# Delta-rule loads issued by the projection, into the space of its dead activations

### What does this kernel compute?

```python
h = rmsnorm(x, ln_in_w) @ w_in
qkv, z_g, b_g, a_g, cq, ckv, kr, z_m = split(h)
qkv, new_conv = causal_short_conv(qkv, conv_buf, w_conv)      # 4 taps, then SiLU
q, k, v = split(qkv); q, k = l2norm(q), l2norm(k)
o_g, new_ssm = gated_delta_rule(q, k, v, g, beta, ssm0)       # S_t = e^g S + beta k (v - e^g S^T k)^T
o_g = rmsnorm(o_g, gdn_norm_w) * silu(z_g)
qm = rmsnorm(cq, q_norm_w) @ w_q_up                           # the "pairs": two heads at a time
o_m = latent_attention(qm, rmsnorm(ckv, kv_norm_w), rope(kr)) * silu(z_m)
y = x + concat(o_g, o_m) @ w_out                              # then a final rmsnorm
```

### What does the change do?

A class `Landing` holds one tile of SBUF, placed where the projection's `hn_hi` lies, with the delta rule's `kv`, `X`, `pc`, `aI`, `aT`, `R`, `o` and its constants as parts of it, and the semaphores of their loads. `project` now issues the loads of the first keys, the constants, the compressed queries, the four pairs of weights, the second keys and the first values. Those loads go out of `delta_rule`'s SyncE program; the load of `prod` stays there.

```diff
+LANDING = 15 * HEADS * P + 5 * P + 24
+class Landing:
+    def __init__(self, space):
+        with ExitStack() as passing:
+            self.place = Space(s.nc, passing, "land").sb("place", [P, LANDING])
...
+    def load(self, eng, d, c, name):
+        w, arrived = {"k": (0, self.k_in), "v": (1, self.v_in)}[name]
+        eng.dma_start(self.kv[:, c % 3, HEADS * w:HEADS * w + HEADS], d[name].rearrange("f p n -> p f n")[:, :, P * c:P * c + P]).then_inc(arrived[c % 3], 16)
+    def load_consts(self, eng, a):
+        for dst, src in ((self.upper, "upper"), (self.lower, "lower"), (self.neg, "neg"), (self.level, "level"), (self.onehot, "onehot"), (self.member, "member")):
+            eng.dma_start(dst, a[src]).then_inc(self.consts_in, 16)
+    def load_pair(self, eng, a, j):
+        for dst, src in zip(self.pair_weights[j], ("w_nope", "w_rope")):
+            eng.dma_start(dst, a[src][j]).then_inc(self.pair_in[j], 16)

 project, SyncE:
             for t in range(FRONT + ASIDE + 1, N):
+                if t == N - 1:
+                    PE.wait(sp, whole[-1], "p0")
+                    PE.wait(sp, len(whole) - 1, "p1")
+                    stored_upto(sp, last_of("k"))
+                    landing.load(sp, d, 0, "k")
+                    landing.load_consts(sp, a)
                 for u in range(2):
                     load_w(t, u)
+            sp.dma_start(landing.cq, d["cq"].rearrange("k p n -> p k n")).then_inc(landing.cq_in, 16)
+            landing.load_pair(sp, a, 0)
+            landing.load(sp, d, 1, "k")
+            for j in range(1, HEAD_PAIRS):
+                landing.load_pair(sp, a, j)
+            stored_upto(sp, last_of("v"))
+            landing.load(sp, d, 0, "v")
             POOL.wait(sp, len(conv) - 1, "tails")
             sp.dma_start(out["conv"], tails[:]).then_inc(tails_out, 16)
             sp.wait_ge(tails_out, 16)

 delta_rule, SyncE:
-            load(0, "k")
-            for dst, src in ((upper, "upper"), (lower, "lower"), (neg, "neg"), (level, "level"), (onehot, "onehot"), (member, "member")):
-                sp.dma_start(dst[:], a[src]).then_inc(consts_in, 16)
-            sp.dma_start(cq, d["cq"].rearrange("k p n -> p k n")).then_inc(cq_in, 16)
-            pair_in_place(0)
-            load(1, "k")
             sp.dma_start(prod[:], a["preset"][:, None, :].to_broadcast([P, HEADS, WIDE])).then_inc(preset_in, 16)
-            pair_in_place(1)
-            pair_in_place(2)
-            pair_in_place(3)
             def load_rest():
-                load(0, "v")
                 sp.dma_start(S_in[:], a["ssm"].rearrange("h k v -> k h v")).then_inc(state_in, 16)
```

More of the change, by code:

```diff
@@ L117, in wait @@
             eng.wait_ge(self.of[name].sem, self.of[name].at(c, name))
+LANDING = 15 * HEADS * P + 5 * P + 24
+class Landing:
+    def __init__(self, space):
+        s = space
+        with ExitStack() as passing:
+            self.place = Space(s.nc, passing, "land").sb("place", [P, LANDING])
+        flat, at = self.place[:], 0
+        part = {}
+        for name, n in (("kv", 6 * HEADS * P), ("X", HEADS * P), ("pc", HEADS * P), ("aI", HEADS * P), ("aT", 2 * HEADS * P), ("R", 2 * HEADS * P), ("o", 2 * HEADS * P),
+                        ("lower", P), ("neg", P), ("upper", P), ("level", 2 * P), ("onehot", 16), ("member", 8)):
+            part[name] = flat[:, at:at + n]
+            at += n
+        assert at == LANDING
+        heads = lambda t: t.rearrange("p (h n) -> p h n", n=P)
+        twice = lambda t: t.rearrange("p (u h n) -> p u h n", u=2, n=P)
+        self.kv = part["kv"].rearrange("p (u f n) -> p u f n", u=3, n=P)
+        self.X, self.pc, self.aI = (heads(part[n]) for n in ("X", "pc", "aI"))
+        self.aT, self.R, self.o = (twice(part[n]) for n in ("aT", "R", "o"))
+        self.level = part["level"].rearrange("p (k n) -> p k n", k=2)
+        self.lower, self.neg, self.upper, self.onehot, self.member = (part[n] for n in ("lower", "neg", "upper", "onehot", "member"))
+        self.cq = self.aI.rearrange("p h n -> p (h n)")[:, 0:C_TILES * OWN].rearrange("p (k n) -> p k n", n=OWN)
+        self.pair_weights = [(self.aT[:, 0], self.aT[:, 1, 0:C_TILES]), (self.o[:, 0], self.o[:, 1, 0:C_TILES]),
+                             (self.R[:, 0], self.R[:, 1, 0:C_TILES]), (self.X, self.pc[:, 0:C_TILES])]
+        self.k_in, self.v_in = ([s.sem(f"{n}_in{u}") for u in range(3)] for n in "kv")
+        self.consts_in, self.cq_in = s.sem("consts_in"), s.sem("cq_in")
+        self.pair_in = [s.sem(f"pair{j}_in") for j in range(HEAD_PAIRS)]
+    def load(self, eng, d, c, name):
[7 more added lines that the diff above has]
+            eng.dma_start(dst, a[src][j]).then_inc(self.pair_in[j], 16)
@@ L143, with project @@
 FIRST_COLUMN = {"q": 0, "k": HEADS * P, "v": 2 * HEADS * P, "zg": Z_G0, "cq": CQ0, "ckv": CKV0, "zm": Z_M0}
-def project(nc, a, d, par, ident, out, stored, g_all, g_hi, g_lo, beta, eg, egl, edl, eg_in, egl_in):
+def project(nc, a, d, par, ident, out, landing, stored, g_all, g_hi, g_lo, beta, eg, egl, edl, eg_in, egl_in):
     tiles = ORDER
@@ L248, in project, with stored_upto @@
         W_AFTER = {0: (0, 1), 1: (2,), 4: (3,), 5: (4,), 6: (5,)}
+        last_of = lambda name: max(t for t in range(N) if kind(t) == name)
+        def stored_upto(eng, t):
+            for u in range(2):
+                eng.wait_ge(stored[u], 16 * len(range(u, t + 1, 2)))
         @block.sync
@@ L581, in own_columns, with delta_rule @@
     return first, P * c + first - OWN0, P - first
-def delta_rule(nc, a, d, par, ident, out, mix, early, projected, g_all, g_hi, g_lo, beta, eg, egl, edl, eg_in, egl_in):
+def delta_rule(nc, a, d, par, ident, out, mix, landing, early, projected, g_all, g_hi, g_lo, beta, eg, egl, edl, eg_in, egl_in):
     with ExitStack() as ctx:
@@ L589, in delta_rule @@
         full = [P, HEADS, P]
-        kv = s.sb("kv", [P, 3, 2 * HEADS, P])
+        kv, X, pc, aI, aT, R, o = landing.kv, landing.X, landing.pc, landing.aI, landing.aT, landing.R, landing.o
+        cq, pair_weights = landing.cq, landing.pair_weights
+        lower, neg, upper, level, onehot, member = landing.lower, landing.neg, landing.upper, landing.level, landing.onehot, landing.member
+        k_in, v_in, cq_in, pair_in, consts_in = landing.k_in, landing.v_in, landing.cq_in, landing.pair_in, landing.consts_in
         q = s.sb("q", [P, OWN_CHUNKS, HEADS, P])
@@ L594, in delta_rule @@
         gm_hi, gm_lo = (s.sb(n, full, F32R) for n in ("gm_hi", "gm_lo"))
-        X, pc, C4, C5, aI, y, Sd = (
-            s.sb(n, full) for n in ("X", "pc", "C4", "C5", "aI", "y", "Sd"))
-        dL, lmat, Y, aT, R, o = (s.sb(n, [P, 2, HEADS, P]) for n in ("dL", "lmat", "Y", "aT", "R", "o"))
+        C4, C5, y, Sd = (s.sb(n, full) for n in ("C4", "C5", "y", "Sd"))
+        dL, lmat, Y = (s.sb(n, [P, 2, HEADS, P]) for n in ("dL", "lmat", "Y"))
         kd = s.sb("kd", [P, 3, HEADS, P])
@@ L604, in delta_rule @@
         S, S_in = (s.sb(n, [P, HEADS, P]) for n in ("S", "S_in"))
-        cq = aI[:].rearrange("p h n -> p (h n)")[:, 0:C_TILES * OWN].rearrange("p (k n) -> p k n", n=OWN)
         spare = y[:].rearrange("p h n -> p (h n)")
         sq_q, rstd_q = spare[:, 0:C_TILES * OWN].rearrange("p (k n) -> p k n", n=OWN), spare[:, C_TILES * OWN:(C_TILES + 1) * OWN]
-        pair_weights = [(aT[:, 0], aT[:, 1, 0:C_TILES]), (o[:, 0], o[:, 1, 0:C_TILES]), (R[:, 0], R[:, 1, 0:C_TILES]), (X[:], pc[:, 0:C_TILES])]
         pairs = [f"pair{j}" for j in range(HEAD_PAIRS)]
-        lower, neg, upper = (s.sb(n, [P, P]) for n in ("lower", "neg", "upper"))
         upper_r, ident_r, neg_r = (s.sb(n, [P, P], F32R) for n in ("upper_r", "ident_r", "neg_r"))
-        level = s.sb("level", [P, 2, P])
-        onehot = s.sb("onehot", [P, BASE])
-        member = s.sb("member", [P, NB])
         mhalf = s.sb("mhalf", [P, 2 * HEADS])
@@ L642, in delta_rule @@
         POOL = Ledger(s, "pool", early=["gmh", "gml", "rs"], queries=["square", "sum01", "sum23", "sum"], solve=["C4", "C5"], decayed=["Sd"]).more(FIRST_OWN, outs=["orms"]).more(CHUNKS - 1, entry=["SI", "Sd0", "SdI"])
-        consts_in, preset_in, state_in, set_up, rounded, ones_set = (s.sem(n) for n in ("consts_in", "preset_in", "state_in", "set_up", "rounded", "ones_set"))
-        k_in, v_in = ([s.sem(f"{n}_in{u}") for u in range(3)] for n in "kv")
-        cq_in, pair_in = s.sem("cq_in"), [s.sem(f"{n}_in") for n in pairs]
+        preset_in, state_in, set_up, rounded, ones_set = (s.sem(n) for n in ("preset_in", "state_in", "set_up", "rounded", "ones_set"))
         q_in, q_zero, gate_in, ssm_out = (s.sem(n) for n in ("q_in", "q_zero", "gate_in", "ssm_out"))
@@ L691, in load @@
                 for name in names:
[L692 to L697, removed]
-            load(0, "k")
-            for dst, src in ((upper, "upper"), (lower, "lower"), (neg, "neg"), (level, "level"), (onehot, "onehot"), (member, "member")):
-                sp.dma_start(dst[:], a[src]).then_inc(consts_in, 16)
```

(14 more changed lines are left out.)

### What does the profiler show before the change?

The page is one execution under the profiler, slowest core; times in us unless marked ns, Lnnn a source line. Parts: engine busy times, 40 slices in busy tenths (PEclk is TensorE's granted clock), DMA queues, the critical chain, the costliest instruction groups (busy, mean ns, idle before and its releaser), DMA issues. The chain is left out here.

```text
span 1142.6 us, 15698 instructions; the slowest of 8 cores (1118.7 to 1142.6 us)
## 1 busy us (share of the span) xinstructions
PE 1032.7 (90%) x6284; PEld 902.9 (79%) x6284; DVE 492.0 (43%) x996; ACT 315.3 (28%) x777; POOL 186.3 (16%) x117
## 2 busy tenths in 40 slices
PE   5989999999999999999977588999996679999995
PEld 4757888888888888888867588888895568877995
DVE  6865123344443333233313566667766832222012
ACT  5731021211111111111015255556543512221000
POOL 4630000000000000000005444444403510000000
PEclk9989999999999999999997799999998789999887
DMA  7438433343344443433367744532102740000961
GB/s 228 115 103 211 122 95 95 95 134 95 101 123 121 111 140 106 131 97 95 95 158 194 155 95 106 156 90 76 41 1 64 170 168 1 1 1 23 315 216 39
DMA packets 75367, 128.02 MB, mean 112 GB/s; under 512 B 17792, under 2 KB 50624, under 8 KB 72992
## 3 DMA queue, kind: packets, MB, share of 16 engines
q1 hardware_dynamic: 63680, 114.04, 36.7%
q10 hardware_dynamic: 11616, 12.99, 3.2%
HBM read 110.71 MB, written 15.20 MB: 110 GB/s over the span
## 5 line engine op out<-in xcount | busy, mean ns | idle before, releaser
L495 PE MATMUL proj_acc<-proj_hn_hi,proj_w_hi 128*128 128x512 f32 (+1 forms) x672 | 265.6, 395 | 21.0 <-DVE proj_w_lo L385 13.3
L495 PE MATMUL proj_acc<-proj_hn_lo,proj_w_hi 128*128 128x512 f32 (+1 forms) x672 | 263.3, 392 | 0.0
L495 PE MATMUL proj_acc<-proj_hn_hi,proj_w_lo 128*128 128x512 f32 (+1 forms) x672 | 263.2, 392 | 0.0
L385 DVE TENSOR_TENSOR proj_w_lo<-proj_w_raw,proj_w_hi 128x512 fp32r<-128x512 f32 (+1 forms) x84 | 70.7, 853 | 242.2 <-ACT proj_w_hi L328 242.2
L495 PEld LDWEIGHTS proj_acc<-proj_hn_hi,proj_w_hi 128*128 128x128 f32 (+1 forms) x672 | 125.5, 187 | 51.2 <-issue 15.3
L495 PEld LDWEIGHTS proj_acc<-proj_hn_hi,proj_w_lo 128*128 128x128 f32 (+1 forms) x672 | 125.6, 187 | 28.3 <-issue 0.7
L495 PEld LDWEIGHTS proj_acc<-proj_hn_lo,proj_w_hi 128*128 128x128 f32 (+1 forms) x672 | 125.6, 187 | 27.2 <-issue 0.6
L328 ACT CAST proj_w_hi<-proj_w_raw 128x512 fp32r<-128x512 f32 (+1 forms) x84 | 50.2, 610 | 266.9 <-PE proj_acc L495 205.2
L539 PE MATMUL proj_acc<-proj_hn_own,proj_w_raw 128*128 128x133 f32 (+1 forms) x832 | 98.3, 278 | 3.5 <-DMA proj_w_raw<-in_w_tiles 3.5
L539 PEld LDWEIGHTS proj_acc<-proj_hn_own,proj_w_raw 128*128 128x128 f32 x832 | 97.5, 190 | 5.0 <-issue 3.7
L311 POOL COPY proj_tails<-proj_region 128x3 f32<-128x3 f32 x24 | 4.5, 186 | 491.4 <-DVE proj_region L418 491.4
(11 more groups left out here) (290 smaller groups left out, 1523.8 us busy)
## 6 DMA issues: line engine op xcount, KB each, us to landing
proj_w_raw<-in_w_tiles SPq DMA_DIRECT2D x96, 512.0 KB, 8.5
mixo_ring<-in_w_out_tiles SPq DMA_DIRECT2D x14, 1024.0 KB, 6.8
proj_region<-in_xT SPq DMA_DIRECT2D x16, 512.0 KB, 4.0
gdn_Lrep<-scratch_blocks SPq DMA_DIRECT2D x16, 512.0 KB
scratch_k<-proj_act_out ACTq DMA_DIRECT2D x8, 512.0 KB, 8.4
scratch_v<-proj_act_out ACTq DMA_DIRECT2D x8, 512.0 KB, 7.4
gdn_kv<-scratch_k SPq DMA_DIRECT2D x8, 512.0 KB, 6.8
gdn_kv<-scratch_v SPq DMA_DIRECT2D x8, 512.0 KB, 8.9
```

The costliest lines, as they stand in the source:

```text
L385: DVE.done(dve.tensor_tensor(w_lo[:, i % SPLIT, :, 0:n], raw_quarter(t, q)[:, :, 0:n], w_hi[:, i % SPLIT, :, 0:n].bitcast(F32), ALU.subtract),
L495: last = pe.matmul(acc_of(t, c)[0:n, :], w[:, i, k % QK, 0:n], h[:, k, cut(c)], start=(k == 0 and j == 0), stop=(k == KT - 1 and j == 2))
```

### How fast was the old version?

| | us |
|---|---|
| median of 2 runs (1146.91 to 1149.19) | 1148.05 |
| the profiled execution's own time | 1144.36 |
| its span, core 0, the slowest | 1142.6 |
| spans of the eight cores | 1118.7 to 1142.6 |
| busy: PE / DVE / ACT / POOL | 1032.7 / 492.0 / 315.3 / 186.3 |

### Faster or slower?

The edit cost 1.5% of the run time.

| | before | after |
|---|---|---|
| median of the timed runs, us | 1146.56 | 1163.3 |
| ratio, with its 95% interval | | 1.0146 (1.0117 to 1.0175) |
| span of the profiled core, us | 1142.6 | 1157.9 |
| spans of the eight cores, us | 1118.7 to 1142.6 | 1133.6 to 1157.9 |

The kernel became 1.46% slower, about 17 us (13.4 to 20.1 us by the interval). 1156 us had been forecast, with 1141 to 1166 us as the range. Disturbed runs are left out of the ratio, not of the medians.

What follows compares the result with a forecast made beforehand. The prediction took the boundary all engines wait at, held by SyncE's last small store, as the bound: 17 us later, less 9 us of saved waits, gave +8 us, from 1148 to 1156 us; range 1141 to 1166 us.

Steps and rivals of the forecast that it cites:

- The store queues behind the loads: End of projection, SyncE's queue: the convolution tails' store, issued last, stands behind 5.33 MB of early loads, landing near 613.5 us.
- The rival: SyncE's queue: packets interleave, the small store does not queue, boundary only about 3 us later, 1142 us; no separate chance.
- The boundary 17 us later: Between projection and delta rule: 5.33 MB at 249 GB/s, 21.4 us, moves the boundary from 596.6 to about 614 us.
- the forecast's own slower case: Early loads: all eight cores reading at once slows them, boundary still later, up to 1168 us; no separate chance.
- The late last weight tile "hides under this": End of projection: 0.85 MB put before the last weight tile delays it at most 3.4 us, hidden under the later boundary.
- 5.8 us come back ahead of the first product: Start of delta rule: waits for first keys and constants vanish, so the first decayed product is built about 5.8 us sooner.
- 3 us come back in the way through DRAM: Delta rule: the first decayed product's bounce through DRAM no longer stands behind three pairs of weights, estimated 3 us saved.
- The sum: Whole kernel: +17 us at the boundary less 9 us back gives +8 us, from 1148 to 1156 us.

### Why was the prediction right, and where its sizes were off?

**Main cause.** The change lets SyncE issue 5.33 MB of loads before the store of the convolution tails, and SyncE waits for this 36 KB store before it leaves the projection. The two stages are divided by a boundary that all engines wait at, so all of them wait for the loads. The boundary moved from 595.2 to 616.1 us (mean of the cores). In a run of the changed kernel with nothing but the store put ahead of the loads it came at 603.5 us, and the kernel, 1.46% slower with the change, was at 0.9992 of its old time (0.9944 to 1.004). The other 8 us have a second cause, what the early loads do to the end of the projection itself: its last weight tile comes late, its last stores land slowly (a median of 9.1 us against 3.2 on core 0), and even with the store put ahead SyncE is issuing loads until 602.1 us (mean). They cancel the gain of 5.8 us behind the boundary.

**The store queues behind the loads: held.** The forecast had it land near 613.5 us on core 0; it landed at 613.4 us. That the two agree so closely is luck, as core 0 had the smallest delay of the eight. The rival, in which packets interleave and a small store overtakes, gave 1142 us and fell: SyncE's queue waited 11.2 us for this store, and putting it ahead of the loads brought the boundary back by 12.6 us. The Trainium skill, "DMA: Bandwidth & Descriptors", section "Queues, rings and completion order", has each DMA engine consume the descriptors of a ring in ring order; the trace agrees, 12.5 us to land for 36 KB issued when 261 GB/s were moving (core 0, 600 to 610 us).

**The boundary 17 us later: right for core 0 (17.3), too small for the mean (20.9).** The term was 5.33 MB at 249 GB/s, 21.4 us, a rate read on core 0 alone. Over the eight cores the store landed 25.0 us later, 213 GB/s. The step that was mis-sized is this rate. Between 580 and 590 us the eight cores of the kernel before moved 201 to 257 GB/s, 231 in the mean (at shares from 0.72 to 0.97), which would have given 23.1 us; with the change they moved 211, 230 and 249 in the means of the three windows from 580 to 610 us. About 2 us stay open. That eight cores load at once may be a reason, as the forecast's own slower case had it (up to 1168 us, beyond its range of 1166), but no run loads on fewer.

**The late last weight tile "hides under this": held for the change as it was made, but what it hid was more than forecast.** At most 3.4 us had been given to this tile, by the bytes put ahead of it (0.86 MB by their sizes, where the forecast had 0.85). SyncE ended its issue 5.9 us later (586.8 against 580.9 us, means), and it then took 11.9 us to land against 9.8; the six small loads of constants alone had kept SyncE busy issuing from 577.7 to 585.6 us on core 0. The last own tile left PSUM 8.1 us late, and on six of the eight cores it waited for TensorE, which had waited for these weights. But the weights aren't the only limit. With the keys and constants moved behind them the tile stayed at 602.3 us, and in the kernel before, with only 3.15 MB of loads that nothing uses added behind the last weight tile, it was at 601.9 (594.1 without them). In both it waited on all eight cores for the stores of earlier own tiles: VectorE's waits for such stores came to 18.0 us on core 0 with the change, 9.5 before. The prediction had no term for slower stores. The Trainium skill, "DMA: Bandwidth & Descriptors", section "Issuing engines are not separate DMA queues", says that DMAs of different issuing engines run on the same 16 engines and interleave; the trace agrees: on core 0 ScalarE's 66.5 KB stores took a median of 9.1 us to land with SyncE's added loads, 3.2 us without.

**5.8 us come back ahead of the first product: held.** From boundary to first product the cores took 19.1 us before and 13.3 after.

**3 us come back in the way through DRAM: missed in the mean.** From first product to first solved row it was 14.0 us before and 13.2 after. The 9.7 us of wait that the estimate rested on were read on core 0, which was the extreme: this way took 16.3 us there, 16.1 on one other core and 12.5 to 14.0 on the other six. On core 0 the change did save 4.0 us. That loads behind the boundary can be in the way is shown by a kernel in which the keys and the constants alone were loaded early and all the rest, the pairs among it, behind the boundary: 16.8 us. That it is the pairs wasn't shown apart.

**The sum.** +8 us was forecast, +14.3 us stood at the first solved row: 3.9 us more at the boundary, 2.4 us less back (6.6 where about 9 had been forecast, from 5.8 and 3). The timed ratio gives +17 us (13.4 to 20.1). So the queueing and the sign were right, the forecast size was about half of the measured one, and the time of 1163.3 us lies less than 3 us below the top of the range. What separates 14 from 17 us wasn't settled; it is of the size of the spread between executions. A lasting effect of the idle gap on TensorE's clock isn't needed: the granted clock of core 0 was 0.50 (its lower level, 1.2 GHz) from 610 to 620 us after and 0.50 from 600 to 610 before, the same ramp only later, and the distance from the first solved row to the end hardly changed (502.5 us before, 501.8 after, means).

### What carries over to other kernels?

Where a queue is consumed in order, a wait for its last, smallest transfer is a wait for every byte in front of it: before loads are hoisted across a boundary, list which completions the boundary waits for, and put those transfers ahead. Then count the bytes against the idle DMA time that is really there: here the DMA engines of core 0 were already busy at a share of 0.97 from 580 to 590 us in the kernel before (0.72 to 0.97 over the cores), and only the last few microseconds ahead of the boundary were free, far too little for 5.33 MB. Look too at what already stands at the end of that queue: the last weight tile and the small stores of the stage that is ending. A gain of 5.8 us in waits behind the boundary was paid with a boundary 8 us later even in the best order tried. Fewer bytes alone did not help where they stood ahead of the last weight tile: with the keys and constants alone, 0.86 MB, the boundary was still 6.7 us late. Those few bytes behind the weights and behind the small store weren't tried, and are the next thing to try.

### What did the runs show of the hardware?

- Loads slow the stores of another issuing engine: with four pairs (3.15 MB) added to SyncE's queue, the chain of tiles that waits for ScalarE's 66.5 KB stores ended 7.8 us later (mean of the cores), and such a store took a median of 8.6 us to land on core 0 instead of 3.2.
- Issuing takes time, and more beside busy DMA engines: right behind the boundary of the kernel before, a load took SyncE 0.4 to 0.6 us to issue; with the change, at a DMA share of 0.97, one took 3.7 us (592.35 to 596.04 us, core 0), and SyncE was busy issuing until 602 us.
- The cores differ: the same 5.33 MB delayed the landing of the store by 21.3 us on core 0, by 27.7 us on core 2 and by 25.0 us in the mean.
